# The sample tile of a hybrid RWKV-7 / retention layer: where its state products and new states stand

## What was changed

All of it is in the part of the mixer that does the sample tile.

- The products with old states (new function `sample_in`) stand ahead of the grams. They alternate between rows 0 to 63 (`par` 0) and rows 64 to 127 (`par` 1), product by product, into different banks. Before, all of one half of the rows came ahead of the other.
- The new retention states are made in two pieces, `ret_sums(0)` ahead of level 1 and `ret_sums(1)` ahead of level 2. VectorE spreads their values (`ret_spread`) ahead of the grams' masks.
- v's share of the RWKV states is multiplied in `token_sums(vblk_d, ...)`, two pairs of heads ahead of the product for y and two behind it, and added by a VectorE instruction of its own (`v_sum`); u's share follows (`u_sum`). Before, u's and v's products were summed in PSUM and added once, so there are four more additions on VectorE.
- The spread values get buffers of their own, made of tiles that are no longer needed (`rv_spread`, `u_spread`).
- VectorE's order in `end()` is written anew: level 2's additions ahead of `norms3` of tile 7, the states' work among the norms of the sample tile. On ScalarE the first step of the silu stands behind the copy of w.
- SyncE stores the retention states first, then the RWKV states, then the sample tile's `yT`.

The diff, cut. SyncE, TensorE and ScalarE:

```diff
+        rv_spread = [past[0:TS, 512 * n:512 * n + 512] for n in range(3)] + [z[0:TS] for z in (kk, kp, t3, ga, e3)]
+        u_spread = [z[g][0:TS].rearrange("p a t -> p (a t)") for z in (X, ET, M) for g in range(2)] + [e1[0:TS], e2[0:TS]]
...
             for o in range(2):
                 r = slice(64 * o, 64 * o + 64)
                 sp.dma_start(ret_p[r], R[r, :, o]).then_inc(st_out.sem, 16)
+            sp.wait_ge(rnew_d.sem, 4)
+            sp.dma_start(ret_s, r0[:]).then_inc(st_out.sem, 16)
+            sp.wait_ge(unew_d.sem, 4)
+            sp.dma_start(wkv_s, s0T[:]).then_inc(st_out.sem, 16)
             store(NT)
...
-            sp.wait_ge(new_d.sem, 4)
-            sp.dma_start(wkv_s, s0T[:]).then_inc(st_out.sem, 16)
-            sp.wait_ge(new_d.sem, 8)
-            sp.dma_start(ret_s, r0[:]).then_inc(st_out.sem, 16)
...
+                if isinstance(t, int) and t == NT:
+                    pe.wait_ge(sw_a.sem, 4)
...
-                if sample:
-                    pe.wait_ge(s0T_in.sem, 32)
-                    for par in range(2):
-                        r = slice(64 * par, 64 * par + 64)
-                        for q in range(4):
-                            for b in range(DB):
-                                out = B[2 + par][0:64, q * P:(q + 1) * P].rearrange("p (w t) -> p w t", w=2)[:, :, b * DS:(b + 1) * DS]
-                                m = mm(out, s0T[r, b, q], arT[r, q, :, b * DS:(b + 1) * DS], start=True, stop=True)
...
+                    token_sums(vblk_d, vnew_p, kt[u], rv_spread, (0, 1))
...
-            def sampled_states(t, u):
-                pe.wait_ge(yT_a.sem, yT_a.at(t))
-                for j in range(8):
-                    bank = B[5] if j % 2 == 0 else B[0]
-                    pe.wait_ge(blk_d.sem, j + 1)
-                    if j >= 2:
-                        pe.wait_ge(new_d.sem, j - 1)
-                    left, right = (X, ET) if j % 2 == 0 else (M, MT)
+            def sample_in():
+                pe.wait_ge(s0T_in.sem, 32)
+                pe.wait_ge(turn_a.sem, turn_a.at(NT, 3))
+                pe.wait_ge(exp_a.sem, exp_a.at(NT))
+                pe.wait_ge(yT_a.sem, yT_a.at(NT - 2))
+                for q in range(4):
+                    for b in range(DB):
+                        for par in range(2):
+                            r = slice(64 * par, 64 * par + 64)
+                            out = B[par][0:64, q * P:(q + 1) * P].rearrange("p (w t) -> p w t", w=2)[:, :, b * DS:(b + 1) * DS]
+                            m = mm(out, s0T[r, b, q], arT[r, q, :, b * DS:(b + 1) * DS], start=True, stop=True)
+                m.then_inc(sw_p.sem, 1)
+                pe.wait_ge(turn_a.sem, turn_a.at(NT, 5))
+                pe.wait_ge(yb_d.sem, yb_d.at(NT - 1, 3))
+                pe.wait_ge(state_d.sem, state_d.at(NT, 0))
+                for q in range(2):
+                    for b in range(DB):
+                        for par in range(2):
+                            r = slice(64 * par, 64 * par + 64)
+                            m = mm(B[6 + par][:, q * TS + b * DS:q * TS + (b + 1) * DS], r0[r, b, q], qT[r, 2 + q, b * DS:(b + 1) * DS], start=True, stop=True)
+                m.then_inc(sw_p.sem, 1)
+            def ret_sums(n):
+                pe.wait_ge(sw_a.sem, 2)
+                for q in range(2):
+                    pe.wait_ge(rblk_d.sem, 2 * n + q + 1)
+                    if n > 0:
+                        pe.wait_ge(rnew_d.sem, 2 * n + q - 1)
                     for o in range(2):
-                        r = slice(64 * o, 64 * o + 64)
-                        if j < 4:
-                            cols = slice((2 * j + o) * NA, (2 * j + o + 1) * NA)
-                            mm(bank[r, :], bt[u][0:TS, cols], left[o][0:TS], start=True, stop=False)
-                            m = mm(bank[r, :], kt[u][0:TS, cols], right[o][0:TS], start=False, stop=True)
-                        else:
-                            h = 2 * (j % 2) + o
-                            m = mm(bank[r, :], kh[u][0:TS, h * NK:(h + 1) * NK], left[o][0:TS], start=True, stop=True)
-                    m.then_inc(new_p.sem, 1)
+                        h = 2 * q + o
+                        m = mm(B[q][64 * o:64 * o + 64, :], kh[0][0:TS, h * NK:(h + 1) * NK], rv_spread[4 * n + h], start=True, stop=True)
+                    m.then_inc(rnew_p.sem, 1)
+            def token_sums(blk, new, keys, spread, pairs, old=None):
+                for j in pairs:
+                    pe.wait_ge(blk.sem, j + 1)
+                    if old is not None:
+                        pe.wait_ge(old.sem, j + 1)
+                    for o in range(2):
+                        h = 2 * j + o
+                        m = mm(B[(5, 7, 2, 3)[j]][64 * o:64 * o + 64, :], keys[0:TS, h * NA:(h + 1) * NA], spread[h], start=True, stop=True)
+                    m.then_inc(new.sem, 1)
...
                 turn(NT, 0)
+                sample_in()
                 grams(NT)
+                ret_sums(0)
                 level(NT, 1, LEVELS_S - 1)
+                ret_sums(1)
                 level(NT, 2, LEVELS_S - 1)
                 chunk(NT, 0, NT // 2, True, LEVELS_S - 1)
+                token_sums(vblk_d, vnew_p, kt[0], rv_spread, (2, 3))
+                token_sums(ublk_d, unew_p, bt[0], u_spread, range(4), vsum_d)
                 turn_y(NT, 0)
                 turn_y(NT, 1)
-                sampled_states(NT, 0)
...
+            def sample_w():
+                act.wait_ge(sw_p.sem, 1)
+                for par in range(2):
+                    cp(wTs[:, par], B[par][0:64, :].rearrange("p (q w t) -> p q w t", q=4, w=2)).then_inc(sw_a.sem, 1)
+            def sample_o():
+                act.wait_ge(sw_p.sem, 2)
+                for par in range(2):
+                    cp(oTs[:, par], B[6 + par][:, 0:2 * TS].rearrange("p (q t) -> p q t", q=2)).then_inc(sw_a.sem, 1)
...
                 turn(NT)
+                sample_w()
                 square_a(NT - 1)
+                sample_o()
                 level(NT, 1)
```

VectorE (`v_sum` and `u_sum` go over pairs of heads):

```diff
+            blk_s = mcs[0:TS, MC_BLK:MC_BLK + DB]
+            def ret_spread():
+                dve.wait_ge(exp_a.sem, exp_a.at(NT))
+                for half in range(2):
+                    for h in range(HB):
+                        src = curB[0][0:TS, 512 + h * NV:512 + (h + 1) * NV].unsqueeze(1).broadcast_to([TS, 4, NV])
+                        out = rv_spread[4 * half + h].rearrange("p (b d) -> p b d", b=4)
+                        m = tt(out, src, blk_s[:, 4 * half:4 * half + 4].unsqueeze(2).broadcast_to([TS, 4, NV]), ALU.mult)
+                        if h % 2 == 1:
+                            m.then_inc(rblk_d.sem, 1)
+            def ret_new(half):
+                for q in range(2):
+                    dve.wait_ge(rnew_p.sem, 2 * half + q + 1)
+                    st = r0[:, 4 * half:4 * half + 4, q]
+                    stt(st, st, mcs[:, MC_CDEC + q:MC_CDEC + q + 1], B[q][:].rearrange("p (b d) -> p b d", b=4), ALU.mult, ALU.add).then_inc(rnew_d.sem, 1)
+            def head_spread(dst, source, done):
+                for h in range(HA):
+                    out = dst[h].rearrange("p (b d) -> p b d", b=DB)
+                    m = tt(out, source(h).unsqueeze(1).broadcast_to([TS, DB, NA]), blk_s.unsqueeze(2).broadcast_to([TS, DB, NA]), ALU.mult)
+                    if h % 2 == 1:
+                        m.then_inc(done.sem, 1)
+            def v_spread():
+                dve.wait_ge(rnew_p.sem, 4)
+                head_spread(rv_spread, lambda h: sh[0][0:TS, 2 * WA + h * NA:2 * WA + (h + 1) * NA], vblk_d)
+            def v_sum(pairs):
+                for j in pairs:
+                    dve.wait_ge(vnew_p.sem, j + 1)
+                    tt(s0T[:, :, j], B[(5, 7, 2, 3)[j]][:].rearrange("p (b d) -> p b d", b=DB), s0T[:, :, j], ALU.add).then_inc(vsum_d.sem, 1)
+            def u_spreads():
+                dve.wait_ge(u_a.sem, u_a.at(NT))
+                dve.wait_ge(x_p.sem, x_p.at(NT, 2 * (LEVELS_S - 1)))
+                dve.wait_ge(mt_p.sem, mt_p.at(NT, 2 * (LEVELS_S - 1)))
+                head_spread(u_spread, lambda h: usb[0:TS, h], ublk_d)
+            def u_sum(pairs):
+                for j in pairs:
+                    dve.wait_ge(unew_p.sem, j + 1)
+                    st = s0T[:, :, j]
+                    tt(st, B[(5, 7, 2, 3)[j]][:].rearrange("p (b d) -> p b d", b=DB), st, ALU.add).then_inc(usum_d.sem, 1)
+                    dve.wait_ge(usum_d.sem, j + 1)
+                    tt(st, st, over(em[0][:, j], NA), ALU.mult).then_inc(unew_d.sem, 1)
...
+                ret_spread()
                 grams(NT, 0, mcs, True)
+                ret_new(0)
                 norms1(NT - 1)
                 level(NT, 1, LEVELS_S - 1)
+                ret_new(1)
                 norms2(NT - 1)
+                level(NT, 2, LEVELS_S - 1)
                 norms3(NT - 1, 1)
-                level(NT, 2, LEVELS_S - 1)
-                tail(NT, 0, mcs, True)
-                norms1(NT)
```

(21 more changed lines are left out.)

91 lines of the change are left out of this document (25 added, 66 removed).

## The computation

```python
def rwkv7_scan(r, w, k, v, kk, a, s0):
    def step(S, inp):
        r_t, w_t, k_t, v_t, kk_t, a_t = inp
        sa = jnp.einsum('bhvk,bhk->bhv', S, -kk_t)
        S = (S * w_t[:, :, None, :] + sa[..., None] * (kk_t * a_t)[:, :, None, :]
             + v_t[..., None] * k_t[:, :, None, :])
        return S, jnp.einsum('bhvk,bhk->bhv', S, r_t)
...
    def step(S, inp):          # retention, one chunk
        sc = jnp.einsum('bhid,bhjd->bhij', qc, kc) * intra
        o = (jnp.einsum('bhij,bhjv->bhiv', sc, vc)
             + jnp.einsum('bhid,bhdv->bhiv', qc, S) * cross[:, :, None])
        S = S * cdec[:, None, None] + jnp.einsum('bhjd,bhjv->bhdv', kc * kdec[:, :, None], vc)
```

## Where the time went without the edit

| | us |
|---|---|
| median of 3 runs | 1791.1 (1790.94 to 1793.34) |
| profiled execution, its own time | 1790.33 |
| its span | 1788.8 |
| TensorE busy | 1535.9 (86%) |
| VectorE busy | 832.5 (47%) |
| ScalarE busy | 374.4 (21%) |
| GpSimd busy | 339.4 (19%) |

### Profiler output for the unedited kernel

The page is one execution under the profiler, slowest core; times in us unless marked ns, Lnnn a source line. Parts: engine busy times, 40 slices in busy tenths (PEclk is TensorE's granted clock), DMA queues, the critical chain, the costliest instruction groups (busy, mean ns, idle before and its releaser), DMA issues. The chain is left out here.

```text
span 1788.8 us, 22932 instructions
## 1 busy us (share of the span) xinstructions
PE 1535.9 (86%) x8498; PEld 992.7 (55%) x8498; DVE 832.5 (47%) x1378; ACT 374.4 (21%) x653; POOL 339.4 (19%) x286
## 2 busy tenths in 40 slices
PE   6999999588988988889889749951999999995887
PEld 3555566387876877777778315530444444442443
DVE  5333111457867867777771744441111111123776
ACT  3010110122322222223120122210222222221332
POOL 0000000044252442542530001103000000002231
PEclk9999999699989999999985569975999999997999
DMA  9655432401012011020100153338999999954331
GB/s 392 249 197 194 164 147 96 186 1 64 13 64 77 1 75 74 4 75 15 32 13 1 53 194 112 113 142 317 420 403 383 378 373 374 378 207 161 120 118 62
DMA packets 65394, 288.03 MB, mean 161 GB/s; under 512 B 7184, under 2 KB 24208, under 8 KB 54424
## 3 DMA queue, kind: packets, MB, share of 16 engines
q1 hardware_dynamic: 53176, 243.00, 35.7%
q0 software_dynamic: 12128, 43.78, 6.6%
HBM read 204.18 MB, written 82.61 MB: 160 GB/s over the span
## 5 line engine op out<-in xcount | busy, mean ns | idle before, releaser
L1921 PE MATMUL ex_ps<-ex_w,ex_xT 128*128 128x512 f32 x512 | 226.8, 596 | 0.8 <-ACT ex_xT L1967 0.8
L292 PE MATMUL pj_ps<-pj_wh,pj_xh 128*128 128x448 f16 (+1 forms) x576 | 196.5, 341 | 14.4 <-DVE pj_wl L181 14.4
L292 PE MATMUL pj_ps<-pj_wl,pj_xh 128*128 128x448 f16 (+1 forms) x576 | 196.5, 341 | 0.0
L292 PE MATMUL pj_ps<-pj_wh,pj_xl 128*128 128x448 f16 (+1 forms) x576 | 196.3, 341 | 0.0
L1921 PEld LDWEIGHTS ex_ps<-ex_w,ex_xT 128*128 128x128 f32 x512 | 95.4, 191 | 109.3 <-issue 109.2
L1332 POOL TENSOR_TENSOR mx_ET<-mx_G,mx_mc 128x512 f32<-128x512 f32 x80 | 116.7, 1476 | 203.1 <-DVE mx_G L1124 176.4
L2001 DVE SCALAR_TENSOR_TENSOR ex_th<-ex_th,ex_ps 128x256 f32<-128x256 f32 x32 | 13.5, 421 | 231.1 <-ACT ex_th L1971 231.1
L1934 PE MATMUL ex_ps<-ex_w,ex_hidT 128*128 128x512 f32 x256 | 115.2, 593 | 0.5 <-issue 0.5
L728 PE MATMUL mx_ps<-mx_M,mx_ET 128*128 128x128 f32 x672 | 89.7, 287 | 14.5 <-DVE mx_M L1120 11.9
L2199 PE MATMUL fi_gate<-h_rows,fi_hh 128*128 128x512 f16 x288 | 87.0, 384 | 14.0 <-DVE fi_hl L181 14.0
L728 PEld LDWEIGHTS mx_ps<-mx_M,mx_ET 128*128 128x128 f32 x672 | 84.2, 201 | 21.2 <-issue 21.1
(11 more groups left out here) (332 smaller groups left out, 2670.8 us busy)
## 6 DMA issues: line engine op xcount, KB each, us to landing
ex_w<-in_w SPq DMA_DIRECT2D x32, 2048.0 KB, 15.3
ex_w<-in_w SPq DMA_DIRECT2D x32, 1024.0 KB, 10.4
sorted_h<-pj_zero POOLq DMA_DIRECT2D x32, 512.0 KB, 3.2
ex_x<-sorted_h SPq DMA_DIRECT2D x32, 512.0 KB, 9.9
sorted_y<-ex_y SPq DMA_DIRECT2D x32, 512.0 KB, 10.2
proj<-pj_out SPq DMA_DIRECT2D x72, 224.0 KB
pj_w<-in_w_mixed SPq DMA_DIRECT2D x4, 1792.0 KB, 14.0
mx_sh<-proj SPq DMA_DIRECT2D x8, 896.0 KB, 6.1
```

Source lines behind the costliest of these rows:

```text
L292: mm = nc.tensor.matmul(bank[b][:, 0:width], x[:, m, k], packed(y, u, mixed)[:, k], start=(k == 0 and n == 0), stop=(k == KD - 1 and n == 2))
L1921: m = mm(B[u][:], xT[u][:, k], w13[w][:, k], start=(k == 0), stop=(k == KD - 1))
```

## On the chip

The kernel now needs 1.8% less time.

The kernel before took 1792.22 us in the runs beside the change (median of 4, 1790.94 to 1795.17), the changed kernel 1760.57 us (median of 4, 1755.10 to 1762.55): ratio 0.982, 95% interval 0.9802 to 0.9838. In a later set of runs the changed kernel took 1757.97 (median of 5) beside 1792.76, ratio 0.9807 (0.9782 to 0.9832). The profiled execution took 1760.41, its span is 1758.8 (before: 1790.33 and 1788.8).

What follows compares the result with a forecast made beforehand. Merge waits for the mixer's last store, so the mixer's end bounds the kernel. Gains of 11.3 us up to y, 13.4 in the tail and 1.2 in landing sum to 25.9, giving a median of 1765 us, range 1757 to 1773.

Steps and rivals of the forecast that it cites:

- RWKV products: Products with old RWKV states, ahead of the grams: 128 records at half clock, halves overlapping, 7.0 to 9.1 us, taken as 7.5.
- retention products: Products with old retention states, ahead of the grams: 64 records at half clock, alternation halving the serial time to 7.0 us.
- levels, `ret_sums(1)`: Levels on TensorE take 12.0 us as before, the clock rising in them; second piece of retention sums 1.8 us at full clock.
- wait ahead of o: Behind level 2 on TensorE: only norms2 still stands ahead of level 2's last addition on VectorE, given 1.0 us.
- o to y, without v's pairs: From o to y's products: took 12.4 us at half clock; full clock for the first part saves 2 us, between 0 and 6.
- from there to the last store: From y's products to the last store's issue: 29.7 us instead of 43.1, VectorE waiting for v's last pairs; 13.4 us less.
- gain in landing: At the mixer's end: the last store is y's, landing in 2.6 us instead of 3.8, 1.2 us less.
- halves do not overlap: Rival on the products with old states: no overlap for narrow products, 28.0 us instead of 14.5, total 1779; 10%.
- the slower one: Rival on the products with old states: every change of halves drains the array, 0.62 us a product, total 1810; 4%.
- the clock stays full: Rival: full clock over retention's products, grams, o to y, y and v's pairs; 16 us less, total 1749; 12%.
- the clock does not rise in the levels: Rival: the clock stays down behind more half-clock work, 10.3 us more, total 1775; 8%.
- VectorE idle less than 2 us behind u's spread: Sign in the tail that the forecast is wrong: it would make VectorE the tail's bound.

Runs made afterwards that it cites:

- e2: Kernel before, only the products with old states alternating between row halves, at their old place behind level 2: 1780.18 us, ratio 0.993.
- e1: Changed kernel with the products with old states going through one half of the rows, then the other, at the same place: 1771.61 us, ratio 0.9889.
- e9: Changed kernel with norms3 of tile 7 ahead of level 2's additions on VectorE again: 1767.46 us, ratio 0.9859.
- e10: Kernel before with alternating products ahead of the grams and level 2's additions ahead of norms3 of tile 7; new states still last: 1767.98 us, ratio 0.9859.
- e4: Changed kernel with the alternating products and both retention sums moved behind level 2: 1766.65 us, ratio 0.9867.
- e7_both: Changed kernel with v's spread ahead of the grams' masks and v's and u's products summed in one bank: 1753.02 us, ratio 0.9764.
- e5: Changed kernel with v's and u's products summed in one bank, so four VectorE additions go: 1757.64 us, ratio 0.9795.
- e3: Kernel before with the alternating products moved ahead of the grams, new states made where they were: 1780.68 us, ratio 0.9941.
- the repeat: Changed kernel with v's spread early and v and u summed in one bank, measured again beside the changed kernel: 1752.68 us, ratio 0.9788.

## Looking back

### Why the prediction was right or wrong

Right in sign, cause of the largest part and, by its range, in size; the sum was 9.8 us too small in the stretch that it describes. By its own terms, forecast and measured:

| step | forecast | measured |
|---|---|---|
| RWKV products | 7.5 | 3.8 |
| retention products | 7.0 | 6.7 |
| grams | 14.9 | 14.6 |
| `ret_sums(0)` | 3.5 | 3.6 |
| levels, `ret_sums(1)` | 13.8 | 12.5 |
| wait ahead of o | 1.0 | 0.5 |
| o to y, without v's pairs | 10.4 | 7.2 |
| from there to the last store | 29.7 | 29.1 |
| gain in landing | 1.2 | 1.2 |

**The halves overlap: right.** Retention came as worked out, e2 has exactly half at 0.50 for both kinds, and e1 takes it away again. The rival that halves do not overlap is out, and so is the slower one: 0.030 us a record with a change of half at each instruction is no drain. The Trainium skill, "TensorEngine Tiling (Array Packing)", Key Properties, has the drain at changes of mode only; by that rule, the trace agrees.

**The RWKV products: wrong by 3.7 us, and this is the first step that failed.** The forecast put all products at half clock. But the earlier trace rows show the clock full until 924, 8 us into the tile, and the products start 3.5 us into it; in the new profile it is full until 926.4, which is all of the RWKV part. And the bound of 0.055 to 0.071 us a record was no bound: the row of 0.071 is one half of the array at full clock, and two halves in turn had to be half of that, as they were taken to be for the retention products. Measured are 3.84 / 128 = 0.030. The sequencer's time of the Trainium skill, "TensorE: Matmul & The Clock Gate", section on why the gap is 56 and not 53.3 ns, was put at 7.9 us for 128 records; per record the trace contradicts it, and the measurement decides. Taken once for each f32 instruction, of which each leaves two records, it would give 4.0 us, an estimate that the trace does not exclude.

**The clock from o on: wrong by 3.2 us.** The term was "2 us less, an estimate between 0 and 6", and "the clock stays full" had 12% as a rival of its own. The reason given was right (the idle time ahead of this place is gone), the size was not: the forecast had the clock full only for a first part of o and half again at y, and the trace has it full over both. e9 and e10 show from both sides what the idle time costs with its clock, 9.0 us for 3.5 more of it and 9.9 for 5.1. e4 adds what was missed: the narrow products had to leave this place as well. The rival as written (full clock over all of it, 1749) did not come either: retention's products and most of the grams ran at half as forecast, y and v's pairs at full.

**The levels: wrong by 1.3.** The forecast had the clock rise in them as before, which was some 5 us after their start (932.62, about 938). It rose after 2.5 us, and they took 10.6 instead of 12.0:

```profile
951.20:953.60 2.40, 2.40 (x13) 2.40 (x12) 2.25 (x5) 0.33 (x1) 0.28 (x1) 0.50 0.00 0
953.70:957.80 4.10, 4.10 (x38) 4.08 (x37) 2.19 (x4) 0.75 (x2) 4.10 (x4) 1.00 0.00 0
```

The rival that the clock does not rise in the levels did not come. It read the earlier trace rows as 5 to 7 tenths for the whole tile; its four slices, 21 to 24, show 8, 5, 5 and 6.

**The tail: right number, wrong engine, and so luck.** The forecast named a wait of VectorE for v's third and fourth pair on TensorE and said that "VectorE idle less than 2 us behind u's spread" would show it wrong. That row is there: u's spread hands to v's sums without a gap at 982.70. Two sizes had shifted against each other. TensorE at full clock was done with v's pairs at 977.8, 55.4 us after the first product where 70.4 were forecast; v's pairs and y took 6.4 us and not 12.3. With TensorE at half clock the forecast's wait is there: e9 shows it. VectorE was late, because its moments of o stood behind v's spread: they start at 974.34, 55.5 us into the tile, in e7_both at 970.56, 52.0 us into it. Part of that lateness is new: two of the spread's instructions took 1.53 and 1.75 us instead of the 0.68 of those around them while GpSimd did its part of the silu:

```profile
970.22 1.37 POOL L1419 TENSOR_TENSOR mx_sg<-mx_sg,mx_one 128x512 f32<-128x512 f32 x1 [11.82 <-ACT mx_sg L997]
971.67 1.60 POOL L1421 TENSOR_TENSOR mx_sg<-mx_sg,mx_curB 128x512 f32<-128x512 f32 x1
```

The forecast's sentence that norms3 and v's spread are "done by 975.8" and its next one, that the moments of o would else be late next, were the right place to look: with o 5.9 us earlier than forecast, counted from the first product, the work that covered them was over before they were. The four additions were said to cost 2.7 us with one on the path. e5 gains 1.6 without them, and 0.7 more goes into its new wait: all four were on the path, as VectorE is the bound. The two errors cancel: VectorE came to its moments of y 12.6 us after v's first product (983.90 - 971.32), where the forecast had it there after 13.0, held up by TensorE.

**The whole time.** 25.9 us forecast, 35.7 in the stretch, 31.7 and 34.8 in the two sets of medians. That the first median came within 4.4 us of the forecast is in part luck too: 5.7 us of the stretch's gain did not show in the profiled span.

What stays open: what lets the clock rise, and when it falls without a wait. In the changed kernel it was full for 3.4 us at the end of the grams, fell, and rose 2.5 us into the levels; in e1 it did not rise in the grams at all. It fell without a wait in e4 and, in the changed kernel, at the end of the RWKV products (926.4). No run was made for it, nor for another place than the one ahead of o.

### What to carry to other kernels

When narrow products are bound by loading their weights and use only half of the array's rows, let the two halves alternate: it halves them. Price a wait of TensorE by the clock of what follows it, not by its length alone; where the trace has a full clock ahead of a wait and half behind it, take the wait away, and keep narrow products out of its place: here neither was enough alone (e3 and e4). After moving work into the shadow of another engine, look for the engine that has no idle time left: here it was VectorE, and four instructions of 0.7 us and a spread moved ahead were worth 4.8 us more (4.2 in the repeat).
